# Gate projections as three rounded-fp32 passes, with buffers, loads and splits of the mixer output moved

**Profile.** The page is one execution under the profiler, slowest core; times in us unless marked ns, Lnnn a source line. Parts: engine busy times, 40 slices in busy tenths (PEclk is TensorE's granted clock), DMA queues, the critical chain, the costliest instruction groups (busy, mean ns, idle before and its releaser), DMA issues. The chain is left out here.

```text
span 1472.4 us, 16596 instructions
## 1 busy us (share of the span) xinstructions
PE 1201.2 (82%) x5340; PEld 672.9 (46%) x5340; DVE 556.6 (38%) x1147; ACT 447.5 (30%) x1080; POOL 378.4 (26%) x484
## 2 busy tenths in 40 slices
PE   5589999999986877887529899999899687787882
PEld 4474454457763323332228644445577532332330
DVE  5235773349333121111164367533581412111123
ACT  3113453352121232232232144534420123232230
POOL 4432000027302323222236120000361032322321
PEclk9799999999977999999959999999999689999996
DMA  6440310130244999999562211101402579999994
GB/s 191 134 105 0 115 37 22 58 115 19 85 189 174 413 409 409 408 406 398 195 227 90 58 57 58 58 5 54 133 0 101 214 279 410 412 410 408 408 372 183
DMA packets 90010, 287.62 MB, mean 195 GB/s; under 512 B 16957, under 2 KB 22164, under 8 KB 80720
## 3 DMA queue, kind: packets, MB, share of 16 engines
q1 hardware_dynamic: 74384, 263.35, 47.1%
q0 software_dynamic: 10880, 16.82, 3.1%
q10 hardware_dynamic: 4672, 6.53, 1.3%
HBM read 280.88 MB, written 24.64 MB: 207 GB/s over the span
## 5 line engine op out<-in xcount | busy, mean ns | idle before, releaser
L1158 PE MATMUL bank<-ring,xeT 128*64 128x512 f32 x1024 | 250.5, 633 | 90.0 <-DMA ring<-w_exp_down_dram 86.9
L901 PE MATMUL bank<-hT,ring 128*128 128x512 f32 x512 | 253.4, 603 | 2.4 <-ACT gate_tanh L571 1.6
L1158 PEld LDWEIGHTS bank<-ring,xeT 128*64 128x64 f32 x1024 | 82.9, 144 | 254.2 <-issue 254.2
L1586 DVE TENSOR_TENSOR gu<-bank,gu_half 64x512 f32<-64x512 f32 x64 | 43.7, 683 | 402.0 <-ACT gu_half L736 402.0
L1177 PE MATMUL bank<-ring,heT 128*64 128x512 f32 x512 | 124.0, 605 | 6.1 <-ACT heT L746 2.2
L736 ACT ACTIVATE gu_half<-bank 64x512 f32<-64x512 f32 x64 | 38.0, 594 | 298.2 <-PE bank L1158 298.2
L1658 POOL TENSOR_TENSOR w_oab_lo<-ring,w_oab_hi 128x512 fp32r<-128x512 f32 x32 | 46.2, 1465 | 301.2 <-ACT w_oab_hi L661 301.2
L901 PEld LDWEIGHTS bank<-hT,ring 128*128 128x128 f32 x512 | 84.0, 191 | 64.1 <-issue 58.6
L1676 POOL DMA_INDIRECT gathered<-h_rows,cur_gather x72 | 75.5, 1048 | 61.6 <-POOL cur_gather L1673 61.6
L1684 POOL DMA_INDIRECT y_rows<-y_expert,cur_scatter x64 | 65.7, 1027 | 56.6 <-POOL cur_scatter L1681 55.8
L1386 DVE TENSOR_REDUCE unit_stats<-bank 128x1 f32<-128x128 f32 (+3 forms) x64 | 31.5, 492 | 125.2 <-PE bank L960 125.2
(11 more groups left out here) (195 smaller groups left out, 2033.2 us busy)
## 6 DMA issues: line engine op xcount, KB each, us to landing
ring<-w_exp_gate_dram SPq DMA_DIRECT2D x64, 1024.0 KB, 10.3
ring<-w_exp_up_dram SPq DMA_DIRECT2D x64, 1024.0 KB, 12.3
ring<-w_exp_down_dram SPq DMA_DIRECT2D x64, 1024.0 KB, 16.9
ring<-w_in_dram SPq DMA_DIRECT2D x12, 2048.0 KB, 7.9
ring<-w_o_dram SPq DMA_DIRECT2D x4, 2048.0 KB, 11.7
y_loaded<-y_rows SPq DMA_DIRECT2D x8, 1024.0 KB, 7.8
ring<-w_oa_dram SPq DMA_DIRECT2D x4, 1024.0 KB, 9.7
ring<-w_ob_dram SPq DMA_DIRECT2D x2, 2048.0 KB, 8.1
```

The lines of the kernel that those rows point to most:

```text
L901: ins = pe.matmul(b[:, :], w[:, k, col:col + P], hT[:, k, :], start=k == 0, stop=k == KD - 1)
L1158: ins = pe.matmul(bank[2 + j % 2][n * SLOTS:(n + 1) * SLOTS, :], xeT[:, j % 2, c, n * SLOTS:(n + 1) * SLOTS], w[:, n * 4 + c], start=c == ...
```

**Starting point.**

| what | value |
|---|---|
| median of 3 runs | 1472.02 us (1470.78 to 1473.1) |
| the profiled execution: its own time, its span | 1474.07 us, 1472.4 us |
| TensorE busy | 1201.2 us, 82% |
| VectorE, ScalarE, GpSimd busy | 556.6, 447.5, 378.4 us |
| gate matmuls (L901), records | 512, 253.4 us busy |
| GpSimd's subtraction w_oab_lo (L1658), 128x512 | 32, 1465 ns each |
| VectorE's product on probs (L1397), up to 128x512, GpSimd idle | 626 ns each |
| VectorE's sum in the merge (L1440), 128x512, GpSimd at work beside it | 1292 ns each |
| mean granted TensorE clock | 0.932 |

**Computes.**

```python
def mixer_block(x, ...):
    h = rmsnorm(x, attn_norm)
    proj = h @ w_in                       # 1184 columns for the mixers, then 2048 gate columns
    qa, ka, va, cq, ckv, kpe, glog = jnp.split(proj, cuts, axis=-1)
    ya = sliding_window_attention(norm(qa), norm(ka), va, a_sinks, rel_table) @ w_oa
    qb = (rmsnorm(cq, q_a_norm) @ w_qb)   # MLA: 8 heads of 96, norm and rope on 32 of them
    kv = (rmsnorm(ckv, kv_a_norm) @ w_kvb)
    ...
    yb = causal_block_attention(qb, kb, vb) @ w_ob
    gates = sigmoid(glog + b_gate)
    ga, gb = gates[..., :D_MODEL], gates[..., D_MODEL:]
    return (ga * ya + gb * yb) @ w_o

for l in range(2):
    x = x + mixer_block(x, ...)
    x = x + hier_moe(rmsnorm(x, ffn_norm[l]), ...)   # 32 experts
```

**Patch.** The gate jobs become three passes (high x high, high x low, low x high) on the split activations that the input projection uses, which stay alive until the gates are done. For this q and k of mixer B move to two buffers elsewhere. ScalarE makes the high half of each job's weights two jobs ahead, GpSimd the low half in place of the raw weights. The gates end two steps earlier. The high tiles of mixer A's output get a buffer of their own and are made in steps 24 to 33, mixer B's from the end of the gates on, one per step. The first output product waits for mixer B's outputs only ahead of its second half. The loads of w_oa, w_ob and w_o get other slots and waits, and the first two w_oa/w_ob splits come later. The descriptor scratch of the software DMA shrinks to 2048 bytes a partition.

```diff
-        qkT = at("qkT", [P, 2 * BH, T], F32, 64 * K)
+        qT_b = at("qT_b", [P, BH, T], F32, 112 * K)
+        kT_b = at("kT_b", [P, BH, T], F32, 48 * K)
...
+        wg_hi = small("w_gate_hi", [P, 2, KD, P], F32R)
+        oa_hi = small("oaT_hi", [P, 4, T], F32R)
...
-        GATES_END = STEPS - 5
+        GATES_END = STEPS - 7
+        OA_SPLIT = [24, 27, 30, 33]
+        WAB_EARLY = [NU + 1, NU + 3]
...
                     load("g0", (k_view(0, 512), w_in_cols(C_GATE, 512)))
-                    sp.wait_ge(pj, 2 * TT)
-                    oa = w_oa[l].rearrange("(g j d) n -> g d j n", g=2, j=4)
-                    load("woa", *[(k_view(3, 1024, 0, 4)[g * AD:(g + 1) * AD], oa[g]) for g in range(2)])
...
                     sp.wait_ge(gates_ps, 12)
-                    load("wob", (k_view(0, 1024, 0, 4), w_ob[l].rearrange("(k p) n -> p k n", p=P)))
-                    sp.wait_ge(sc, NU)
+                    load("woa", *[(k_view(0, 1024, 0, 4)[g * AD:(g + 1) * AD], oa[g]) for g in range(2)])
+                    sp.wait_ge(gates_ps, JOBS)
+                    load("wob", (k_view(2, 1024, 0, 4), w_ob[l].rearrange("(k p) n -> p k n", p=P)))
                     load("wo0", (k_view(4, 512), wo_v[:, :, 0:512]))
                     load("wo1", (k_view(5, 512), wo_v[:, :, 512:1024]))
...
+                    def gate_hi(q):
+                        raw, _ = gate_raw(q)
+                        if q % 4 == 0:
+                            act.wait_ge(w_in_dma[("g0", "g2", "g1", "g3")[q // 4]], 16)
+                        if q >= 2:
+                            act.wait_ge(gates_ps, q - 1)
+                        act.activation(wg_hi[:, q % 2, :, :], raw, ACT.Copy).then_inc(wg_h, 1)
...
                     gate_tanh(0)
+                    gate_hi(2)
                     mla_T(0)
                     mla_rows(2)
                     gate_tanh(1)
+                    gate_hi(3)
                     mla_T(1)
                     mla_rows(3)
                     gate_tanh(2)
                     gate_tanh(3)
                     mla_T(2)
+                    gate_hi(4)
                     mla_T(3)
+                    gate_hi(5)
...
-                        if s in (NU - 6, NU - 3):
-                            wab_split(0 if s == NU - 6 else 1)
-                        for _ in range(2):
-                            if s > GATES_END + 1 and oab_done < 7:
-                                oab_split()
+                            if done + 1 < JOBS:
+                                gate_hi(done + 1)
+                        if s in OA_SPLIT:
+                            oab_split()
+                        if s in WAB_EARLY:
+                            wab_split(WAB_EARLY.index(s))
+                        if s > GATES_END + 1 and oab_done < 7:
+                            oab_split()
...
                         if k == 0:
+                            pe.wait_ge(wg_h, q + 1)
+                            pe.wait_ge(wg_l, q + 1)
...
-                        ins = pe.matmul(b[:, :], w[:, k, col:col + P], hT[:, k, :],
-                                        start=k == 0, stop=k == KD - 1)
+                        pe.matmul(b[:, :], wg_hi[:, q % 2, k, :], hT_hi[:, k, :], start=k == 0, stop=False)
+                        pe.matmul(b[:, :], wg_hi[:, q % 2, k, :], hT_lo[:, k, :], start=False, stop=False)
+                        ins = pe.matmul(b[:, :], lo[:, k, :], hT_hi[:, k, :], start=False, stop=k == KD - 1)
...
                         if m == 0:
                             pe.wait_ge(te, NU)
-                            pe.wait_ge(oe, 8)
...
                         for z in range(2):
+                            if m == 0 and z == 1:
+                                pe.wait_ge(oe, 8)
...
+                    def gate_lo(q):
+                        raw, lo = gate_raw(q)
+                        pool.wait_ge(wg_h, q + 1)
+                        pool.tensor_tensor(lo, raw, wg_hi[:, q % 2, :, :].bitcast(F32), ALU.subtract).then_inc(wg_l, 1)
...
+                        if i == 9:
+                            gate_lo(0)
+                    gate_lo(1)
                     for tt in range(TT):
                         pool.wait_ge(p2_ss, tt + 1)
                         r = st1[:, :, :].rearrange("p a b -> p (a b)")[:, 16 * tt:16 * tt + 16]
                         rstd(r, r, 16, QK).then_inc(p2_rs, 1)
+                        if tt >= 2:
+                            gate_lo(tt)
+                    for q in range(4, JOBS):
+                        gate_lo(q)
...
-    nc = bacc.Bacc("TRN2", target_bir_lowering=False, num_devices=1)
+    nc = bacc.Bacc("TRN2", target_bir_lowering=False, num_devices=1, dynamic_dma_scratch_size=2048)
```

More of the change, by code:

```diff
@@ L176, in trunk @@
         c_lo = [at("c0_lo", [P, KD, 512], F32R, 0), at("c1_lo", [P, KD, 512], F32R, 16 * K)]
-        oab_hi = at("oabT_hi", [P, 2, 4, T], F32R, 112 * K)
+        ob_hi = at("obT_hi", [P, 4, T], F32R, 112 * K)
         oab_lo = at("oabT_lo", [P, 2, 4, T], F32R, 128 * K)
-        WAB = [3, 0]
+        WAB = [0, 2]
         wab_hi = at("w_oab_hi", [P, 2, 2, 4, P], F32R, 188 * K)
@@ L183, in trunk @@
         WO = [4, 5]
-        wo_hi = [at("w_o_hi0", [P, KD, 512], F32R, 32 * K), at("w_o_hi1", [P, KD, 512], F32R, 0)]
+        wo_hi = [at("w_o_hi0", [P, KD, 512], F32R, 48 * K), at("w_o_hi1", [P, KD, 512], F32R, 0)]
         wo_lo = [at(f"w_o_lo{n_}", [P, KD, 512], F32R, 16 * s_ * K) for n_, s_ in enumerate(WO)]
@@ L243, in trunk @@
         cmax = small("count_max", [P, 1], I32)
+        wg_hi = small("w_gate_hi", [P, 2, KD, P], F32R)
+        oa_hi = small("oaT_hi", [P, 4, T], F32R)
+        oab_hi = (oa_hi, ob_hi)
         assert base + misc <= nc.sbuf_usable_end, (base + misc, nc.sbuf_usable_end)
@@ L265, in slot @@
             return ring[:, s * 4096 + off:s * 4096 + off + n]
+        wg_lo = [at(f"w_gate_lo{s_}", [P, KD, 512], F32R, 16 * s_ * K) for s_ in (0, 2)]
         EXP_OFF = [2 * 6144, 0, 6144, 3 * 6144]
@@ L349, in trunk @@
         wo_ps, xw = sem("wo_ps"), sem("x_mixed")
+        wg_h, wg_l = sem("w_gate_hi_ok"), sem("w_gate_lo_ok")
         f_sq, f_rs, h2_ok, h2t_ps, h2T_ok, lg_ps, h2_dma = (sem(n) for n in (
@@ L404, in gate_job, with gate_raw @@
             return 2 * z_, j_ * P, gate_t[c_ // 2][:, j_, z_, :], 4 * (c_ // 2) + j_, z_, b_
+        def gate_raw(q):
+            s_, col_, _, _, z_, _ = gate_job(q)
+            cols_ = slice(col_, col_ + P)
+            return slot(s_).rearrange("p (k n) -> p k n", k=KD)[:, :, cols_], wg_lo[z_][:, :, cols_]
         with nc.Fori(0, L) as l:
@@ L437, in _ @@
                     sp.wait_ge(gates_ps, 12)
-                    load("wob", (k_view(0, 1024, 0, 4), w_ob[l].rearrange("(k p) n -> p k n", p=P)))
-                    sp.wait_ge(sc, NU)
+                    oa = w_oa[l].rearrange("(g j d) n -> g d j n", g=2, j=4)
+                    load("woa", *[(k_view(0, 1024, 0, 4)[g * AD:(g + 1) * AD], oa[g]) for g in range(2)])
+                    sp.wait_ge(gates_ps, JOBS)
+                    load("wob", (k_view(2, 1024, 0, 4), w_ob[l].rearrange("(k p) n -> p k n", p=P)))
                     wo_v = w_o[l].rearrange("(k p) n -> p k n", p=P)
@@ L548, in _ @@
                             act.wait_ge(w_in_dma["c1"], 16)
+                        if i in (9, 10):
+                            gate_hi(i - 9)
                         if i < TT:
@@ L577, in mla_T @@
                             act.wait_ge(p2_tp, 4 * tt + b + 1)
-                            act.activation(qkT[0:QK, 4 * b:4 * b + 4, tt * P:(tt + 1) * P],
+                            act.activation((qT_b, kT_b)[b // 2][0:QK, 4 * (b % 2):4 * (b % 2) + 4, tt * P:(tt + 1) * P],
                                            bank[4 + (4 * tt + b) % 3][0:QK, :].rearrange("p (h q) -> p h q", h=4),
@@ L669, in oab_split @@
                         z, k = divmod(oab_done, 4)
-                        if oab_done == 0:
-                            act.wait_ge(gates_ps, JOBS)
+                        if oab_done == 4:
+                            act.wait_ge(sc, NU)
                         act.wait_ge(oe, 4 + k + 1 if z else 4)
-                        act.activation(oab_hi[:, z, k, :], oab[:, z, k, :], ACT.Copy).then_inc(oab_h, 1)
+                        act.activation(oab_hi[z][:, k, :], oab[:, z, k, :], ACT.Copy).then_inc(oab_h, 1)
                         oab_done += 1
@@ L700, in _ @@
                     act.wait_ge(w_in_dma["wo1"], 16)
-                    act.wait_ge(y_ps, KD)
                     for k in range(KD):
+                        if k == 0:
+                            act.wait_ge(y_ps, KD)
                         act.activation(wo_hi[1][:, k, :], wo_tile(1, k), ACT.Copy).then_inc(wo_h[1], 1)
@@ L888, in gate_matmul @@
                         q, k = divmod(i, KD)
-                        slot_, col, _, _, _, b = gate_job(q)
-                        if q % 4 == 0 and k == 0:
```

(26 more changed lines are left out.)

**After the run.** Run time stayed within half a per cent, up by 0.29%.

The changed kernel takes 1479.03 us (median, 1473.31 to 1480.56), the kernel before 1473.10 us beside it. The ratio is 1.0029, with a 95% interval of 1.0016 to 1.0043: slower by 0.3%, where 1451 us was forecast. The profiled execution took 1480.56 us, its span is 1478.9 us, and the mean granted clock fell from 0.932 to 0.914.

A forecast was written before the change was run, and what follows sets the result against it. TensorE was taken as the limit while attention runs. Per layer, mixer B -11, mixer A -3, output -1.5, MLA +3 and projection +2 made -10.5 us; two layers -21, giving 1451 us, 8 in 10 between 1433 and 1466.

The forecast's parts named there:

- The MLA term: Beside MLA in each layer: nothing saved, and 3 us of new wait for job 3's low half behind a GpSimd rstd.
- The saving in mixer A: In mixer A's units: some 35 cheaper gate products worth 7 us a layer, of which 3 us were kept.
- the allowance: GpSimd's low halves: 3 us of new wait in MLA; in mixer A, slowed VectorE leaves 3 of 7 us saved.
- The output: At the mixer output: early loads and splits give back 1 to 2 us, entered as -1.5 us a layer.
- the merge's operations: VectorE operations of 1,292 ns next to GpSimd in the merge, taken to suggest how low halves slow VectorE in mixer A.
- A product in three passes costs less: Gate products: three passes take 0.68 us against about 0.86, saving 0.18 to 0.21 us for each of 128 a layer.
- a ceiling of 50: All gate products of both layers: about 50 us saved at most, not all of it on the path.
- Mixer B keeps nearly all of it: In mixer B's stretch: some 60 cheaper products with VectorE busy only 36.29 us, so 11 us a layer saved.
- The projection stage costs 2 us: In the projection stage of each layer: copies and subtractions put there add 2 us.
- The smaller descriptor scratch does not bind: Software DMA scratch: should not bind, because scatters and gathers come only a few at a time; no time entered.
- The rival named for the other side: GpSimd's subtractions stretch VectorE's chains in MLA and mixer A some 12 us a layer: 1478 us; slower had chance 0.06.

**Why the prediction was wrong.**

The forecast was 1451 us, a gain of 21. The measured time is 1479.03 us, 0.3% slower (ratio 1.0029, interval 1.0016 to 1.0043).

The main cause of the slower time is GpSimd's new subtractions. They hold VectorE, which is part of the chains of the MLA stretch and of mixer A, and one of them comes late for TensorE. With all 32 subtractions left out and everything else as it was, the kernel took 1455.46 us: 23.6 us less than the changed kernel by the medians, 20.8 by the ratios to the kernel before (0.9888 against 1.0029). VectorE was then busy 558.4 us, near the 556.6 of before, instead of 589.3.

The forecast knew of the work on GpSimd, and had allowed for it 3 us of wait in MLA and 4 of the 7 us of mixer A's saving, 14 us in both layers, beside a share in the 2 us a layer of the projection stage. So what they cost beyond this is at most 7 to 10 us of the 28 us by which it missed. The steps that failed are these, each a term of the sum:

- The MLA term: +3 us for a wait alone, where +8.5 us were measured. Held operations on VectorE and ScalarE's copies stood at nothing in it.
- The saving in mixer A: 7 us before the allowance, where 3.1 us were measured even without a subtraction.
- The output: -1.5 us, where +2.4 and +4.2 us were measured.

The mechanism behind the allowance was wrong as well. The forecast let GpSimd slow VectorE as the merge's operations had been slowed (1292 ns where 626 were seen without GpSimd). In fact an operation that meets a subtraction waits to its end: 3.88 us for 1.76, 2.74 for 0.69, and 1.44 for 0.16 on two elements a partition. The extra is the rest of the other engine's instruction, up to 2.3 us, and has nothing to do with the size of one's own. The Trainium skill says in "SBUF — State Buffer", section "Who interferes with whom", that a VectorE instruction with two SBUF inputs contends with a GpSimd instruction that reads SBUF, and in the section "Summary: rules for kernel authors" of the same page that the one of the two that issues second is blocked until the first finishes. The trace agrees, both ways round: a VectorE product that started 0.28 us ahead of a subtraction kept its 0.69 us, and the subtraction took 2.64 us for 2.38.

Point by point:

- A product in three passes costs less: right, but by less than forecast. Among other gate products it takes 0.69 us (124.40 to 125.09 in the changed trace) where it took 0.86. Between attention products, counted from start to start without the waits, it takes 0.81 us where it took 0.94, a saving of 0.13 us and not of 0.18 to 0.21. TensorE's busy time fell by 20.4 us in all, and by 31.1 without the subtractions, where the forecast had a ceiling of 50.
- Mixer B keeps nearly all of it, 11 us a layer: right, 10.3 and 10.4 us. VectorE is busy 11.4 us longer there too, but it has slack in that stretch: without subtractions the stretch was only 0.6 us shorter.
- Mixer A saves 7 us and keeps 3 of them: wrong. It became 0.6 to 0.8 us longer. Without subtractions it was 3.1 us shorter than before, so they cost 3.7 us, close to the 4 allowed. That the allowance fits is luck, as the factor behind it is not what happens. What failed is the 7: TensorE's gate products took 26.6 us there without subtractions and 29.1 before, since each saves only 0.13 us and the records show 33 of them instead of 31. The gates end two steps earlier, so more fall into each step.
- MLA becomes 3 us longer because job 3's low half stands behind the last rstd: the wait was there, 8.23 us, and TensorE's job 3 ended last in the stretch, 1.8 us behind VectorE's chain. But the wait alone is not the cost of 8.5 us. With the low halves one row tile earlier it shrank to 0.87 us and the stretch stayed at 56.2 us, since two subtractions then held VectorE's chain, and TensorE waited 5.68 us at its end. With one subtraction left in the stretch MLA took 52.7 us, without any 50.2, so in the changed kernel, with its 55.8 us, they cost 5.6 us. ScalarE's high copies ahead of its q and k copies cost 1.8 to 2.4 us of the rest (48.4 us without low halves and with the copies behind), and 1.1 us above the 47.3 of before is left. The granted clock was 0.96 there and 1.00 before; that this accounts for it was not tested.
- The projection stage costs 2 us: too much. From its first matmul to the first gate matmul, layer 1 took 95.4 us, against 96.2 before, and layer 2 75.5, against 76.3.
- The output gives back 1.5 us: wrong in sign, it cost 2.4 and 4.2 us. The forecast saw that w_ob lands late but let the early splits outweigh it. The weight tile sets the start: TensorE waited 3.67 us for its low half and then ran at half clock. With only the first w_oa tile split earlier the kernel took 1473.11 us, ratio 1.0001, 4 us less than the changed kernel by the ratios.
- The smaller descriptor scratch does not bind: right as far as the trace tells. From the first expert matmul of layer 2 to the end both kernels took 288.5 us.

The rival named for the other side, VectorE's chains of MLA and mixer A stretched by some 12 us a layer and 1478 us, is close to what happened. The subtractions cost these two stretches 9.3 us a layer, part of it as the late low half, and about a third of the gap to the forecast came from the output. So that its time fits to 1 us is in part luck. It had a chance of 0.06. The merge's operations of twice their usual length were the sign of it: the forecast took the factor from their mean and did not ask for the mechanism behind it. That mean, 1292 ns in layer 1, hides a spread: single sums of one size took from 0.69 to 1.75 us. The 626 ns beside it mixes two sizes, 692 ns for 128x512 and 425 for 128x256.

**What to carry to other kernels.**

Before moving work to an idle GpSimd, look at what VectorE does in the same stretch. If its chain sets the pace and has operations with two SBUF inputs, or a scaling of an SBUF tile like the held one of mixer B, count each GpSimd instruction as up to its whole length on that chain, whatever the size of the VectorE operation. Look at the spread of single operations and not only at the mean. Place the work where VectorE waits for something else or where the other stretch has slack, as mixer B had. And when a wait of 8 us is taken away, look first for the next chain that ends at the same place: here the stretch was as long as with the wait, 56.2 us against 55.8.

**What the runs showed of the hardware.**

The hold is selective. Beside one and the same 2.41 us subtraction a reduction (0.42 us) and an operation with one operand from PSUM (0.42 us) ran at their usual length, and an operation on two elements from each of two SBUF operands took 1.44 us instead of 0.16. The page "SBUF — State Buffer" of the Trainium skill has both in the section "Who interferes with whom": a VectorE instruction with at most one SBUF input does not contend outside the modes that use two ports, and a reduction never does. This trace agrees for both. One SBUF input is no safeguard by itself: a multiplication of one SBUF tile of 128x512 by a scalar for each partition took 2.66 us beside a subtraction instead of 0.49.

After waits of 3.67 and 8.23 us TensorE's passes stood 0.43 us apart instead of 0.23, the half clock, and did so for 5.3 us after the shorter wait and 4.0 us after the longer one. Passes 0.43 us apart were also seen from 180.41 us on, soon after a wait of only 0.70 us, so the length of the last wait does not settle it. With the first w_oa tile split earlier, and 0.6 us of wait ahead of the first output product, they stood 0.23 to 0.24 us apart from the second pass on, and were at half clock only after the 2.56 us wait ahead of the second tile. Here the wait was moved, not removed, and its clock cost moved with it.
